# Four reorderings around TensorE's short waits: attention's weight halves, key scores, gate weights, last expert pairs

**Trace summary.** How to read it: one execution, slowest core, us unless ns; L and a number is a source line. 1 busy time by engine, 2 the same in 40 slices (tenths; PEclk the granted TensorE clock), 3 DMA queues, 4 the chain that set the end, 5 groups by cost and what they waited for, 6 DMA issues and landing times.

```text
span 2083.2 us, 40117 instructions
## 1 busy us (share of the span) xinstructions
PE 2030.6 (97%) x16694; PEld 1973.8 (95%) x16694; DVE 1548.5 (74%) x2770; ACT 1119.3 (54%) x1743; POOL 279.5 (13%) x265
## 2 busy tenths in 40 slices
PE   7999999999999999999999999999999999999998
PEld 7898998999999999999999999998889999999998
DVE  6887789774999777877876668655567887867764
ACT  5567678545444666654544445455345554445553
POOL 0000000002887644420000000000110000000000
PEclk9999999999999999999999999999999999999999
DMA  5443433667555344446766776433115677655553
GB/s 195 166 153 137 154 121 118 217 208 247 183 185 189 134 142 142 143 152 217 257 235 235 251 248 247 166 125 111 56 50 199 244 257 267 208 189 172 185 181 121
DMA packets 104436, 375.41 MB, mean 180 GB/s; under 512 B 11584, under 2 KB 12224, under 8 KB 103872
## 3 DMA queue, kind: packets, MB, share of 16 engines
q1 hardware_dynamic: 104256, 372.86, 51.3%
HBM read 370.71 MB, written 2.10 MB: 179 GB/s over the span
## 4 chain that ended last, share of the span: by engine, by line
PE 72%; DVE 18%; ACT 5%; DMA 3%; issue 2%; POOL 0%; SPq 0%; POOLq 0%; DVEq 0%; ACTq 0%
PE ps L374 20%; PE ps L375 19%; PE ps L376 19%; DVE wl L1552 3%; PE ps L782 3%; DVE arenap L1910 2%; ACT wh L1100 2%; DMA raw<-in_ada 1%; DVE arena L1705 1%; PE ps L571 1%; PE ps L460 1%; PE ps L461 1%; DVE arenap L1875 1%; PE ps L462 1%; DVE arenap L1870 1%
## 5 line engine op out<-in xcount | busy, mean ns | idle before, releaser
L374 PE MATMUL ps<-xah,wh 128*128 128x256 f32 x2800 | 798.0, 285 | 6.5 <-DVE wl L1552 3.2
L375 PE MATMUL ps<-xal,wh 128*128 128x256 f32 x2800 | 787.1, 281 | 0.0
L376 PE MATMUL ps<-xah,wl 128*128 128x256 f32 x2800 | 786.8, 281 | 0.0
L1100 ACT ACTIVATE wh<-raw 128x1024 fp32r<-128x1024 f32 (+1 forms) x608 | 620.6, 1036 | 283.7 <-PE ps L376 138.9
L1552 DVE TENSOR_TENSOR wl<-raw,wh 128x1024 fp32r<-128x1024 f32 (+2 forms) x539 | 637.6, 1203 | 182.1 <-ACT wh L1100 181.0
L374 PEld LDWEIGHTS ps<-xah,wh 128*128 128x128 f32 x2800 | 528.2, 189 | 20.6 <-issue 8.8
L375 PEld LDWEIGHTS ps<-xal,wh 128*128 128x128 f32 x2800 | 528.2, 189 | 0.5 <-issue 0.2
L376 PEld LDWEIGHTS ps<-xah,wl 128*128 128x128 f32 x2800 | 528.1, 189 | 0.0
L2283 POOL TENSOR_TENSOR wl<-raw,wh 128x1024 fp32r<-128x1024 f32 (+1 forms) x69 | 162.8, 2364 | 1166.8 <-ACT wh L1100 1166.6
L374 PE MATMUL ps<-hh,wh 128*128 128x256 f32 x1024 | 290.8, 284 | 8.9 <-DVE wl L1552 7.2
L376 PE MATMUL ps<-hh,wl 128*128 128x256 f32 x1024 | 288.4, 282 | 0.0
(11 more groups left out here) (351 smaller groups left out, 2988.7 us busy)
## 6 DMA issues: line engine op xcount, KB each, us to landing
raw<-in_pu SPq DMA_DIRECT2D x128, 512.0 KB, 3.2
raw<-in_pv SPq DMA_DIRECT2D x128, 512.0 KB, 3.8
raw<-in_ada SPq DMA_DIRECT2D x96, 512.0 KB, 4.2
raw<-in_ff_up SPq DMA_DIRECT2D x88, 512.0 KB, 3.5
raw<-in_w_xbc SPq DMA_DIRECT2D x32, 512.0 KB, 3.2
raw<-in_ff_down SPq DMA_DIRECT2D x32, 512.0 KB, 3.6
raw<-in_w_z SPq DMA_DIRECT2D x16, 512.0 KB, 3.2
raw<-in_w_so SPq DMA_DIRECT2D x16, 512.0 KB, 4.4
```

The source lines that it names most:

```text
L374: mm(o, w0, x0, start=start, stop=False, skip_group_check=skip)
L375: mm(o, w0, x1, start=False, stop=False, skip_group_check=skip)
L376: return mm(o, w1, x0, start=False, stop=stop, skip_group_check=skip)
L1100: put(W.hi(i), W.raw(i), ACT.Copy).then_inc(S["high"], 1)
```

**Old kernel.**

- median of 3 runs: 2081.85 us (2081.39 to 2085.42)
- profiled execution, its own time: 2085.03 us
- its span: 2083.2 us
- TensorE matmuls busy: 2030.6 us, 97%
- VectorE busy: 1548.5 us, 74%
- ScalarE busy: 1119.3 us, 54%
- GpSimd busy: 279.5 us, 13%
- chain that ended last, by engine: TensorE 72%, VectorE 18%, ScalarE 5%, DMA 3%

**Task.**

```python
# attention, 16 heads of 64, one block of 256 keys: scores, bias, softmax, values
s = jnp.where(dist_own >= 0, s_own - slopes * dist_own, -jnp.inf)
p = jax.nn.softmax(s, axis=-1)
out = jnp.einsum('bhql,bhld->bhqd', p, v_own)
# beside it: projection of x to xbc and a depthwise convolution over 4 tokens, then SiLU
xbc = jax.nn.silu(causal_depthwise_conv(xbc, conv_w, conv_b))
...
# expert layer: 8 heads, 128 x 128 experts, 16 chosen of them for each token and head
q = (xt @ w_q).reshape(T, PEER_HEADS, PEER_QDIM)
s1 = jnp.einsum('thd,hkd->thk', q[..., :half], keys1)
s2 = jnp.einsum('thd,hkd->thk', q[..., half:], keys2)
v1, i1 = lax.top_k(s1, PEER_TOPK)
v2, i2 = lax.top_k(s2, PEER_TOPK)
cand = v1[..., :, None] + v2[..., None, :]
sv, pos = lax.top_k(cand, PEER_TOPK)
gw = jax.nn.softmax(sv, axis=-1)
act = jnp.einsum('td,thkd->thk', xc, u)
y = jnp.einsum('thk,thkd->td', jax.nn.gelu(act) * gc, v)
```

**Modification.** Four edits that keep all arithmetic and change order or place. TensorE forms the key scores of heads 0 to 3 of both key tables first, and waits for those only for the eviction of query tile 3; ScalarE evicts them in the same order. The expert pairs of the last three turns (61 to 63) take their accumulators from banks 4 to 7 alone. In attention ScalarE makes the high halves one unit further ahead (four past the scores) before the exponentials. The exponential of the gate weights stands at the end of ScalarE's turn 27, where it stood at the end of turn 26.

```diff
--- before.py
+++ after.py
@@ -744,14 +744,14 @@
                 elif i > 1:
                     tile(("pq", i), "w_pq", 2 * i, 8, XA, n2, HIGH, mo)
             run(mo)
-            for s in range(2):
-                u = W.add(("keys", s), "keys", s, 0, 1024, whole=True)
-                wk = W.raw(u)
-                for tt in range(2):
-                    for hf in range(2):
+            both_keys = [W.add(("keys", s), "keys", s, 0, 1024, whole=True) for s in range(2)]
+            for hf in range(2):
+                for s, u in enumerate(both_keys):
+                    wk = W.raw(u)
+                    for tt in range(2):
                         key = ("ks", s, tt, hf)
                         P = take(key, HIGH)
-                        t.wait_ge(*B.is_empty(("pq", 7)))
+                        t.wait_ge(*B.is_empty(("pq", 3 + 4 * hf)))
                         t.wait_ge(*W.loaded(u))
                         for a in range(4):
                             h = 4 * hf + a
@@ -761,7 +761,7 @@
                         W.free[u] = B.is_full(key)
 
             def expert_in(key, i0):
-                P = take(key)
+                P = take(key, HIGH if i0 >= 2 * (TURNS - 3) else range(8))
                 for half in range(2):
                     i, hi, lo = unit(("pu", i0 + half), "pu", i0 + half, 0, 1024, 128)
                     for k in range(8):
@@ -1184,7 +1184,7 @@
                 if h < 16 and not odd:
                     for n in (h, h + 1):
                         i = n % 4
-                        halves(B.units[("sc", n)] + AHEAD)
+                        halves(B.units[("sc", n)] + AHEAD + 1)
                         a.wait_ge(*B.is_empty(("sc", n)))
                         if n >= 4:
                             a.wait_ge(*B.is_full(("turn", n - 4)))
@@ -1280,9 +1280,9 @@
             for i in range(8):
                 P = bank(("pq", i))
                 put(flat(pq[:, 2 * i:2 * i + 2, :]), P[:, :], ACT.Copy).then_inc(B.empty(("pq", i)), 1)
-            for s in range(2):
-                for tt in range(2):
-                    for hf in range(2):
+            for hf in range(2):
+                for s in range(2):
+                    for tt in range(2):
                         P = bank(("ks", s, tt, hf))
                         put(flat(sco[:, tt, s, 4 * hf:4 * hf + 4, :]), P[:, :], ACT.Copy).then_inc(B.empty(("ks", s, tt, hf)), 1)
             a.wait_ge(S["spill"], 16)
@@ -1324,7 +1324,7 @@
                     if T < 256:
                         put(two[:, :, T:256], pair(P)[:, :, T:256], ACT.Gelu).then_inc(S["u_plain"], 1)
                     put(pair(P)[:, :, 0:T], pair(P)[:, :, 0:T], ACT.Gelu).then_inc(S["u_gelu"], 1)
-                if n == FIRST - 3:
+                if n == FIRST - 2:
                     a.wait_ge(S["gw_sub"], 1)
                     put(gw3, gw3, ACT.Exp).then_inc(S["gw_exp"], 1)
                 if n == FIRST - 1:
```

**Predicted.** TensorE was taken to bound the kernel, busy 2030.6 of 2083.2 us. Four gains, 1.82 + 0.73 + 2.47 + 1.70 = 6.72 us, were cut to about 5.9 us, giving 2076.0 us, range 2073.0 to 2080.0 us.

**Outcome.** About level: a run takes 0.28% less time than it did.

Over 20 runs each, the changed kernel takes 2080.28 us (2076.54 to 2083.80) and the kernel before 2086.42 us (2079.72 to 2092.06); the ratio is 0.9972, 95% interval 0.9963 to 0.9981. That is 0.28%, or 5.8 us (4.0 to 7.7 us), faster. (The ratio is estimated over the runs and can differ a little from the quotient of the two medians, which lie 6.1 us apart.) The profiled execution of the changed kernel has a span of 2077.6 us, 5.6 us less than before. TensorE's matmuls are busy for 2030.6 us in both, so between these two traces the whole 5.6 us is idle time of TensorE.

A forecast was written before the change was run, and what follows sets the result against it.

The forecast's parts named there:

- Attention: TensorE's waits of 0.62 and 1.20 us for low halves go, as ScalarE makes high halves before the exponentials: up to 1.82 us.
- The feared way to a slower kernel: Copy delays exponentials 1.04 us in each of eight head pairs; 8.3 us lost against 4.9 won, 2085.3 us; chance slower 0.05.
- Keys: Before the keys, TensorE's 0.73 us wait for the last query tile's eviction goes; heads 0 to 3 need only four tiles.
- Last expert pairs: Before the output accumulators, TensorE's wait for VectorE to free the last pair's bank goes in the upper banks: 1.70 us.
- Gate weights: Near 673 us, ScalarE's exponential a turn later removes TensorE's wait for GpSimd's low half, weights still ahead of transposes: 2.47 us.
- The allowance of 0.8 us: Some gain comes back as small new waits in attention or the output experts' weight stream: 6.72 us becomes about 5.9 us.

**Why the prediction was wrong in one step and in its level, and right in the other steps.**

The forecast was that four short waits of TensorE, 6.72 us together, would go and some 0.8 us come back, from 2081.85 us to 2076.0 us with a range of 2073.0 to 2080.0 us. The kernel became 0.28% faster, as large a step as was forecast (5.85 of 2081.85 us is 0.28%), but the measured 2080.28 us lies 0.28 us above the range, and the sum behind it was not the one predicted: by the waits in the traces 3.63 us were won, not 5.9 us. That the step nevertheless came out at 0.28% is luck, since some 2 us of it have no shown cause.

**The main cause of the outcome** is that TensorE's waits vanished at three places and nothing took their place there: 0.62 and 1.20 us in attention, 0.73 us before the keys, 1.70 us before the first output unit of the experts, 4.25 us together. With these three edits and without the later exponential of the gate weights, the kernel was already at 0.9969 (0.9954 to 0.9984) of the time before; with the later exponential alone it was at 1.0000 (0.9988 to 1.0012).

- **Attention, right by the trace.** The claim was that the high half can be made before the exponentials because ScalarE idles there. Both waits went, and ScalarE still waits for the score rows. The margin was thinner than the 4.50 us that the forecast named: ahead of the exponentials at the wait of 1.20 us ScalarE had idled 1.60 us, and 0.65 us of it is left. The edit alone measured 2084.09 against 2086.08 us, 0.10% (predicted 0.09%, 1.82 us), with an interval that just reaches no change (0.9979 to 1.0001). The feared way to a slower kernel, later exponentials that hold up the transposes, shows nowhere.
- **Keys, right by the trace.** The claim was that the key scores of heads 0 to 3 can start before the last query tile is evicted, as they need only the first four tiles. The gap of 0.73 us is gone, and VectorE starts its selection 7.97 us after the first key matmul where it was 8.05 us. This edit wasn't run alone.
- **Last expert pairs, right by the trace.** The claim was that in the upper banks the output accumulators needn't wait for the last pair's bank. The 1.70 us went; this edit alone measured 2083.48 against 2086.08 us, 0.09% (predicted 0.08%), again with an interval that just reaches no change (0.9981 to 1.0001).
- **Gate weights, wrong.** The exponential of the gate weights was moved one turn later, which was to save TensorE's wait of 2.47 us for GpSimd's low half. The step that failed is "a turn later the input is there at about the time ScalarE asks", and with it that the weights come ahead of the transposes. ScalarE asked at 670.2 us and got its input at 674.06 us. I took the end of VectorE's selection from the kernel before as a fixed moment. It depends on ScalarE's stall, which the edit removes. While ScalarE stood still for 5.18 us, it fed GpSimd no high halves; GpSimd stood still too, and VectorE's last sixteen selections ran in 5.92 us. With ScalarE going on, GpSimd subtracts beside them, two of them take 2.56 us in place of 0.38 us, and the sixteen take 10.31 us. From its first selection to ScalarE's exponential VectorE's chain took 159.8 us before (513.42 to 673.23 us) and 164.2 us after (509.87 to 674.06 us). The weights came 1.90 us late for the transposes, and GpSimd's one-hot rows 1.19 us late for the second gate matmul. The term was +2.47 us; the traces before and after give -0.62 us, and the comparison with the kernel that has only the exponential put back gives +0.28 us, because 0.88 us is lost at the second gate matmul there too. In the times it is nothing either way: moved alone, it gave a ratio of 1.0000 (0.9988 to 1.0012). When GpSimd merely wrote zeros for the two weight units whose subtractions fell beside the selections, with no read of SBUF, the sixteen took 6.03 us, both waits vanished, and the kernel measured 2076.35 us (0.9953, 0.9936 to 0.9970), so by the traces the missed 2.47 us were to be had but for this contention.

  The Trainium skill, page "SBUF — State Buffer", section "Who interferes with whom", says that a VectorE instruction with two SBUF inputs contends with a GpSimd instruction that reads SBUF, not with one that only writes it. The same page, section "Terms", calls the port pair that the two share exclusive and held for the full instruction, with the loser fully blocked. These traces agree: 2.56 us for a selection of two SBUF inputs, where one of GpSimd's subtractions takes about 2.4 us, and about 0.4 us beside a memset.
- **The allowance of 0.8 us for waits that come back** was the right sort of caution at the wrong place: what came back was 3.09 us, all at the gate weights.
- **The level.** I set out from 2081.85 us, the median of three runs. Over 20 runs the same kernel had 2086.42 us, and single runs from 2079.72 to 2092.06 us. By the same ratio the forecast from there would have been 2080.6 us, so it is the base, 4.6 us too low, that put the measured time outside the range. A range of 7 us for an absolute time was too narrow for a base so thinly measured.

**What stays open.** By the waits the changed kernel should be 4.25 - 0.62 = 3.63 us faster; 5.8 us were measured, with an interval that begins at 4.0 us. The kernel without the later exponential has the same surplus (3.35 us by its waits, 0.31% or 6.5 us measured, from 3.3 us on), and so has the one with the two low halves written as zeros (6.72 us by its waits, 0.47% or 9.8 us measured, from 6.3 us on), while the attention and bank edits alone measured about what their waits say, 0.10% and 0.09%, with intervals of 0.1% to either side, wide enough to hide 1 to 2 us each. Between the two profiled executions 1.32 of the 2 us lie in the waits before the output units of the experts (7.18 and 5.86 us). Those can't be the reason for the medians, since over all kernels tried they scatter from 5.86 to 8.42 us whatever the edit. Nor can the granted clock: of runs at a mean granted clock of 0.993, the changed kernel's six average 2079.8 us and thirteen of the kernel before 2085.7 us. The keys edit alone, and the edits in pairs, weren't tried, so about 2 us have no shown cause. Of the intervals named here only the first lies wholly above the sum of its waits, and by little (4.0 against 3.63 us).

**What to carry to other kernels.**

Where TensorE is 97% busy, its few single waits can be read off the timeline one by one and removed, provided that the engine which gets earlier work has idle time at that place (ScalarE had 1.60 us for a copy of 1.04 us here). That each is worth its length is what the traces say; times that scatter by 0.5% can't show it for one wait. Before the end of a chain on VectorE is taken as a fixed moment, look at what GpSimd does beside it and whether the change lets GpSimd work on: a stall that is removed upstream may have been what kept GpSimd quiet. Take an absolute time from more than three runs when the expected step is 0.3%.

**What the runs showed of the hardware.**

- A blocked VectorE instruction isn't shown as idle but as long: three of VectorE's selections of chosen experts of 2.56 us (starts 661.1, 664.4 and 666.8 us) among sixteen with a median of 0.38 us in the changed kernel, one of 2.53 us in the kernel before, and one of 2.55 us with GpSimd's two subtractions replaced by memsets, one for each of GpSimd's subtractions that was under way. Busy time of VectorE rose with it, from 1548.5 to 1553.7 us, with the same instructions.
- GpSimd's instructions get longer too: six one-hot rows took 6.37 us where the last two fell beside VectorE's work on the low halves (1.65 and 2.38 us, the others some 0.6 us), and 3.56 us when all but the end of the last was done before it.
- The time of one kernel moves with the mean granted clock of TensorE: runs of the kernel before averaged 2090.6 us at 0.990 (3 runs), 2085.7 us at 0.993 (13) and 2080.9 us at 0.996 (2), some 1.6 us for each 0.001.
